# Six late modulation blocks: the sum over partitions as two fp32r products one round later, in place of one f32 product

### What does this kernel compute?

```python
def adaln_norm(x, c, g, w_ada, b_ada):
    mod = jax.nn.silu(c) @ w_ada + b_ada
    shift, scale, gate = jnp.split(mod, 3, axis=-1)
    h = rms_norm(x, g) * (1.0 + scale[:, None, :]) + shift[:, None, :]
    return h, gate[:, None, :]

def first_block(x, c, norm_g, ada_w, ada_b, nsa_w_in, ...):
    for i in range(DEPTH):
        h, gate = adaln_norm(x, c, norm_g[i], ada_w[i], ada_b[i])
        ...
        x = x + gate * y
    return rms_norm(x, final_g)
```

### What does the change do?

For the six blocks of the first layer's attention, the f32 tile is split into a high part (an ACT copy to fp32r) and a low part (tile minus high, on DVE), in unused columns of the first weight buffers. PE multiplies each by ones in fp32r and accumulates both in the bank. This pair no longer ends round p but stands in round p + 1, behind its scores and ahead of its turns. ACT casts in round p, between its exponentials and its near steps, and copies the result back at the start of round p + 1, ahead of its copies of the turned probabilities. DVE subtracts at the end of round p, behind its operations on the head outputs. The two blocks of the second layer's attention keep the f32 product; the other edits renumber the semaphore counts.

```diff
--- before.py
+++ after.py
@@ -455,9 +455,36 @@
                     ins = pe.matmul(bank[32 * k:32 * k + 32, :], cb[:, half * ADA_K + k, :], w[:, k, :], start=(half == half0), stop=(half == 1))
                 ins.then_inc(late["part"], 1)
 
+        def late_summed(c):
+            return 2 * c + 1 if c < LATE_NSA else LATE_NSA + c + 1
+
+        def late_taken(count):
+            return 2 * min(count, LATE_NSA) + max(count - LATE_NSA, 0)
+
+        late_hi, late_lo = whi[0][:, 2048:2048 + ADA_W], wlo[0][:, 2048:2048 + ADA_W]
+        late_ones = whi[0][:, 2048 + ADA_W:2048 + ADA_W + P]
+
+        def late_cast(act_, c):
+
+            if c == 0:
+                act_.copy(late_ones, ones[:])
+            act_.wait_ge(late["summed"], late_summed(c))
+            act_.copy(late_hi, late_dst[c]).then_inc(late["taken"], 1)
+
+        def late_lower(dve, c):
+
+            dve.wait_ge(late["taken"], 2 * c + 1)
+            dve.tensor_tensor(late_lo, late_dst[c], late_hi.bitcast(F32), ALU.subtract).then_inc(late["summed"], 1)
+
+        def late_full_parts(pe, c, bank):
+
+            pe.wait_ge(late["summed"], late_summed(c) + 1)
+            pe.matmul(bank[:], late_ones, late_hi, start=True, stop=False)
+            pe.matmul(bank[:], late_ones, late_lo, start=False, stop=True).then_inc(late["full"], 1)
+
         def late_full(pe, c, bank):
 
-            pe.wait_ge(late["summed"], c + 1)
+            pe.wait_ge(late["summed"], late_summed(c))
             pe.matmul(bank[:], ones[:], late_dst[c], start=True, stop=True).then_inc(late["full"], 1)
 
         def late_sum(dve, c, bank):
@@ -926,7 +953,7 @@
                 if behind is not None:
                     behind(p)
 
-        def att_act(act_, name, between=None, behind=None, summed=False):
+        def att_act(act_, name, between=None, behind=None, summed=False, ahead=None):
             n, b0 = len(att_jobs[name]), att_base[name]
 
             def copies(p):
@@ -939,6 +966,8 @@
                     act_.copy(probT[:, j % 4, :], TB[j % 2][:, 0:SW]).then_inc(att["turned"], 1)
 
             for p in range(n // 2 + 1):
+                if ahead is not None:
+                    ahead(p)
                 if p >= 1:
                     copies(p)
                 for i in (2 * p, 2 * p + 1):
@@ -1770,10 +1799,10 @@
                 elif p == 1:
                     compressed_scores()
                 elif p == 5:
-                    pe.wait_ge(late["taken"], 2)
+                    pe.wait_ge(late["taken"], late_taken(2))
                     compressed_turn()
                 elif p in OUT_AT:
-                    pe.wait_ge(late["taken"], sum(at < p for at in LATE_AT))
+                    pe.wait_ge(late["taken"], late_taken(sum(at < p for at in LATE_AT)))
                     compressed_out(OUT_AT.index(p))
                 elif p in LATE_AT:
                     c = LATE_AT.index(p)
@@ -1782,28 +1811,25 @@
                     else:
                         if p > OUT_AT[0]:
                             pe.wait_ge(nsa_s["cmp_summed"], sum(at < p for at in OUT_AT))
-                        pe.wait_ge(late["taken"], c)
+                        pe.wait_ge(late["taken"], late_taken(c))
                     late_parts(pe, c, G[3])
                 elif p == H:
                     turn_half(0, 0, out_ready, 1)
 
-            def nsa_after(p):
-
-                if p in LATE_AT:
-                    late_full(pe, LATE_AT.index(p), G[3])
-
             def nsa_mid(p):
 
                 if p == 2:
                     compressed_scores_turn()
+                elif p - 1 in LATE_AT:
+                    late_full_parts(pe, LATE_AT.index(p - 1), G[3])
 
             pe.wait_ge(mod1_loaded, 16)
             pe.wait_ge(nsa_s["v_ready"], NT + 1)
             def late_all_taken():
 
-                pe.wait_ge(late["taken"], LATE_NSA)
-
-            att_pe(pe, "nsa", nsa_behind, nsa_after, late_all_taken, nsa_mid)
+                pe.wait_ge(late["taken"], late_taken(LATE_NSA))
+
+            att_pe(pe, "nsa", nsa_behind, None, late_all_taken, nsa_mid)
 
             project_out(0, "nsa_out", (out_ready, 1), (out_ready, 2), "h1", norm_tiles(1))
 
@@ -1861,7 +1887,7 @@
             def dil_behind(p):
 
                 if p == 0:
-                    pe.wait_ge(late["taken"], LATE_NSA + 1)
+                    pe.wait_ge(late["taken"], late_taken(LATE_NSA + 1))
                 if p < 2:
                     weave_turn(pe, "dil", 2 * p)
                     weave_turn(pe, "dil", 2 * p + 1)
@@ -1880,7 +1906,7 @@
             pe.wait_ge(dil_s["v_ready"], NT + 1)
             def gate_taken():
 
-                pe.wait_ge(late["taken"], LATE)
+                pe.wait_ge(late["taken"], late_taken(LATE))
 
             att_pe(pe, "dil", dil_behind, dil_after, gate_taken)
             keep_busy(1, G[1])
@@ -2272,8 +2298,6 @@
                 if p == 5:
                     sc_e.wait_ge(nsa_s["cmp_turned"], 1)
                     sc_e.copy(pcT[:], G[3][0:8 * NCMP, :].rearrange("p (b c) -> p b c", b=4)).then_inc(nsa_s["cmp_taken"], 1)
-                if p in LATE_AT:
-                    late_take(sc_e, LATE_AT.index(p), G[3])
                 if p == H:
                     sc_e.wait_ge(hi_done, part0["nsa_out"] + 1)
                     high_out("nsa_out", 1, (0,))
@@ -2298,11 +2322,18 @@
             def item_quarters(i):
 
                 if i % 2 == 1:
+                    if i // 2 in LATE_AT:
+                        late_cast(sc_e, LATE_AT.index(i // 2))
                     near_quarters(i - 1)
                     near_quarters(i)
 
+            def late_block(p):
+
+                if p - 1 in LATE_AT:
+                    late_take(sc_e, LATE_AT.index(p - 1), G[3])
+
             sc_e.wait_ge(used, split0["nsa_in"] + NSA_C)
-            att_act(sc_e, "nsa", between=item_quarters, behind=late_copies)
+            att_act(sc_e, "nsa", between=item_quarters, behind=late_copies, ahead=late_block)
             project_out(0, "nsa_out", "nsa")
 
             def dil_high(b, j):
@@ -2883,6 +2914,8 @@
                     compressed_prob()
                 elif p in OUT_AT:
                     compressed_out(OUT_AT.index(p))
+                elif p in LATE_AT:
+                    late_lower(dve, LATE_AT.index(p))
                 elif p == 15:
                     dve.wait_ge(proj["nsa_in"]["taken"], 2 * NSA_C)
                     dve.wait_ge(nsa_s["cmp_added"], 4)
@@ -2907,7 +2940,7 @@
                 at = slice(half * OUT_K * OUT_W // 2, (half + 1) * OUT_K * OUT_W // 2)
                 ins = TT(out_low(1)[half], ring[:, (first["nsa_out"] + 1) % SLOTS, at], out_high(1)[half].bitcast(F32), ALU.subtract)
             ins.then_inc(lo_done, 1)
-            dve.wait_ge(late["taken"], LATE_NSA)
+            dve.wait_ge(late["taken"], late_taken(LATE_NSA))
 
             def norm_1(t):
                 if t == 1:
@@ -2991,7 +3024,7 @@
             turn_low(dve, "o1", only=0)
             share_group(2)
             turn_low(dve, "o1", only=1)
-            dve.wait_ge(late["taken"], LATE)
+            dve.wait_ge(late["taken"], late_taken(LATE))
             g_final = next_vec()
 
             def norm_2(t):
```

### What did one profiled run look like?

How to read it: one execution, slowest core, us unless ns; L and a number is a source line. 1 busy time by engine, 2 the same in 40 slices (tenths; PEclk the granted TensorE clock), 3 DMA queues, 4 the chain that set the end, 5 groups by cost and what they waited for, 6 DMA issues and landing times.

```text
span 976.1 us, 15145 instructions
## 1 busy us (share of the span) xinstructions
PE 948.2 (97%) x5586; PEld 792.1 (81%) x5586; DVE 643.6 (66%) x1180; ACT 478.9 (49%) x823; POOL 201.6 (21%) x188
## 2 busy tenths in 40 slices
PE   5999999999999999999999999999999999999996
PEld 2799666878886889878888888879997888888885
DVE  3657566875764775677766666676447776766665
ACT  1453578535445745583344444444558334444442
POOL 2015337203960401180000000010018100000001
PEclk9999999999999999999999999999999999999998
DMA  9865655434565256223465554535521446555541
GB/s 372 356 251 171 221 212 199 147 130 173 204 218 199 91 186 234 87 82 135 176 253 207 205 207 181 188 141 202 199 88 63 153 162 255 183 182 186 187 179 43
DMA packets 24103, 178.35 MB, mean 183 GB/s; under 512 B 3791, under 2 KB 4223, under 8 KB 7927
## 3 DMA queue, kind: packets, MB, share of 16 engines
q1 hardware_dynamic: 19840, 166.70, 46.0%
q0 software_dynamic: 2224, 8.94, 2.8%
q10 hardware_dynamic: 1991, 2.07, 0.8%
HBM read 176.65 MB, written 1.05 MB: 182 GB/s over the span
## 4 chain that ended last, share of the span: by engine, by line
PE 85%; DVE 9%; DMA 2%; ACT 2%; POOL 1%; issue 1%; SPq 0%; DVEq 0%; ACTq 0%; POOLq 0%
PE G L1323 12%; PE G L1324 12%; PE G L1325 12%; PE S L1443 8%; PE T L1443 8%; PE S L1442 4%; PE T L1442 3%; PE G L1567 2%; PE T L542 2%; PE G L1584 1%; PE G L1576 1%; PE T L637 1%; DVE wlo L2442 1%; DMA early<-in_ada_w 1%; PE G L455 1%
## 5 line engine op out<-in xcount | busy, mean ns | idle before, releaser
L2578 DVE TENSOR_TENSOR wlo<-ring,whi 128x2048 fp32r<-128x2048 f32 x88 | 154.4, 1759 | 88.3 <-ACT whi L2148 53.1
L1323 PE MATMUL G<-whi,hTh 128*128 128x308 f32 (+3 forms) x480 | 163.8, 341 | 0.5 <-DVE hTl L583 0.3
L1325 PE MATMUL G<-whi,hTl 128*128 128x308 f32 (+3 forms) x480 | 161.1, 336 | 0.0
L1324 PE MATMUL G<-wlo,hTh 128*128 128x308 f32 (+3 forms) x480 | 161.1, 336 | 0.0
L2442 DVE TENSOR_TENSOR wlo<-ring,whi 128x1024 fp32r<-128x1024 f32 (+3 forms) x66 | 105.1, 1631 | 65.1 <-ACT whi L1999 64.9
L1443 PE MATMUL S<-hT,whi 128*128 128x512 f32 x336 | 122.1, 397 | 0.0
L1443 PE MATMUL T<-hT,whi 128*128 128x512 f32 x336 | 120.7, 394 | 0.0
L1323 PEld LDWEIGHTS G<-whi,hTh 128*128 128x128 f32 x480 | 90.2, 188 | 11.3 <-DVE hTl L583 2.4
L2143 ACT CAST whi<-ring 128x2048 fp32r<-128x2048 f32 x44 | 83.9, 1907 | 26.3 <-PE S L1602 17.0
L1999 ACT CAST whi<-ring 128x1024 fp32r<-128x1024 f32 (+3 forms) x66 | 75.2, 1187 | 43.6 <-PE G L1325 30.1
L1324 PEld LDWEIGHTS G<-wlo,hTh 128*128 128x128 f32 x480 | 90.3, 188 | 5.6 <-issue 0.7
(11 more groups left out here) (426 smaller groups left out, 1873.9 us busy)
## 6 DMA issues: line engine op xcount, KB each, us to landing
ring<-in_ffn SPq DMA_DIRECT2D x44, 1536.0 KB, 6.4
ring<-in_dil_w_in SPq DMA_DIRECT2D x16, 1024.0 KB, 4.8
ring<-in_cd_w_in SPq DMA_DIRECT2D x10, 1232.0 KB, 5.3
ring<-in_ada_w SPq DMA_DIRECT2D x12, 1024.0 KB, 6.7
early<-in_ada_w SPq DMA_DIRECT2D x8, 1024.0 KB, 10.1
ring<-in_nsa_w_in SPq DMA_DIRECT2D x5, 1432.0 KB, 6.0
ring<-in_ab_w_in SPq DMA_DIRECT2D x4, 1440.0 KB, 6.6
vec<-in_vecs POOLq DMA_DIRECT2D x11, 512.0 KB, 5.3
```

Of the source, the lines that this page charges most:

```text
L1323: pe.matmul(out_, act_h, w_h, start=first_, stop=False)
L1324: pe.matmul(out_, act_h, w_l, start=False, stop=False)
L1325: return pe.matmul(out_, act_l, w_h, start=False, stop=last_)
L2578: TT(wlo[b][:, part], ring[:, b, part], whi[b][:, part].bitcast(F32), ALU.subtract).then_inc(st[what + "_lo"], 1)
```

### What were the times without the change?

| | |
|---|---|
| time, median of 3 runs | 978.63 us (977.47 to 978.66) |
| time of the profiled execution | 977.86 us |
| its span in the profile | 976.1 us |
| mean granted TensorE clock | 0.997 |
| PE busy | 948.2 us (97%) |
| DVE busy | 643.6 us (66%) |
| ACT busy | 478.9 us (49%) |
| POOL busy | 201.6 us (21%) |
| chain that ended last, share of PE | 85% |

### What did the forecast say?

PE's instruction order was taken to set the pace. Four blocks' delays of 1.2 to 3.6 us plus 0.6 and 0.7 from round 11 gave 2.5 to 4.9, less slack 2.6 us slower: 981.2 us, range 977.6 to 984.0.

### Did it help?

New time over old: 1.0085, so slower.

| | before | after |
|---|---|---|
| time, median | 978.08 us (977.47 to 978.66, 6 runs) | 986.69 us (982.76 to 988.93, 6 runs) |
| profiled execution, its time / span | 977.86 / 976.1 us | 986.63 / 984.7 us |
| mean granted TensorE clock of the profiled execution | 0.997 | 0.993 |
| PE busy | 948.2 us | 950.4 us |
| DVE / ACT busy | 643.6 / 478.9 us | 647.5 / 481.2 us |

The ratio is 1.0085, 95% interval 1.0063 to 1.0107: the change makes the kernel 8.6 us slower. The runs of after also spread more, and their time goes with the clock: 982.76 us at a mean clock of 0.998, 984.82 at 0.996, 986.63 and 986.76 at 0.993, 988.93 at 0.991 and 988.29 at 0.990.

A forecast was written before the change was run, and what follows sets the result against it.

The forecast's parts named there:

- PE's order sets the pace and the f32 product hardly waits: Between 110 and 180 us PE is almost never free; DVE's sum ends at 159.93, the full sum starts at 160.14.
- The pair costs 0.46 us in place of 0.97: In each of six blocks two products started 0.23 apart replace the 0.97 us product: 0.5 us less PE work.
- PE stalls for the low part, and turns come 0.3 to 0.9 us later per block: Low part ready at 161.7 to 162.3, PE's scores out at 161.0; turns at 162.2 to 162.8 instead of 161.96.
- Four blocks make 1.2 to 3.6 us: The delay of the turns, 0.3 to 0.9 us per block, added up over four blocks.
- From round 11 on, so in the fifth and sixth blocks, cast and subtract add 0.6 and 0.7 us: From round 11 the chain goes over ACT, GpSimd and DVE, so cast and subtract lengthen it by 0.6 and 0.7 us.
- Cast and subtract as added work on ACT and DVE: The cast takes ACT 0.59 us and the subtract DVE 0.69; both were counted into the chain from round 11 on.
- Some slack in ACT and DVE takes the sum of 2.5 to 4.9 down to 2.6 us: The summed delays, 2.5 to 4.9 us, less slack that ACT and DVE still have, leave the kernel 2.6 us slower.
- The strongest way to the other side, no stall and 975.7 us: DVE subtracts before PE finishes the scores, the tail has slack, six times 0.5 us return; faster by over 0.2%: chance 0.14.
- later bound: Low part ready at about 162.3, with the 0.80 us DVE operation in front; near 161.7 if that is short.

### Why was the prediction wrong?

The main cause: PE, which runs in order, now meets the two fp32r products (the pair) ahead of the turns of the next round, where their low part isn't ready. It waits 0.8 us or more in each of six blocks, 2.07 us in the fifth, and in that longest wait the TensorE clock drops to half for some 10 us. With PE given a small useless product in these waits the clock stayed up and the kernel took 983.11 us: 5.1 us of the loss are the waits (983.11 - 977.98, interval 3.1 to 6.4), and the other 3.5 us of the 8.6 are what the clock's fall adds, on the median. With the same products, cast and subtract, but the pair behind the turns, the kernel took 978.85 us against 977.91 before. With the fifth block alone spared its wait, a wait of 2.47 us came up in the sixth, the clock fell there, and the kernel took 986.61 us.

Point by point:

- *PE's order sets the pace and the f32 product hardly waits.* Right. With the f32 product moved to the new place, without cast and subtract, there was no wait and the kernel took 978.38 us.
- *The pair costs 0.46 us in place of 0.97.* Near: from its start to the turns it takes 0.57 us (154.71 to 155.28), so PE saves about 0.4 us.
- *PE stalls for the low part, and turns come 0.3 to 0.9 us later per block.* Right for the fourth block, where the turns start 4.78 us behind the parts (150.50 to 155.28) and before 4.29 (148.62 to 152.91): 0.49 us later. Behind them the compressed products, which wait for ACT's copy of the result (it ends at 156.06, they start at 156.12), and the values add another 0.2, so that two rounds take 9.69 us in place of 8.97. It doesn't hold for the fifth block, from whose times in the kernel before it was worked out: there the turns came 2.3 us later (6.69 behind the parts in place of 4.37). The sum has a slip too: turns at 162.2 to 162.8 in place of 161.96 are 0.2 to 0.8 us later, not 0.3 to 0.9.
- *Four blocks make 1.2 to 3.6 us.* Right: the lag grows from 0.21 us at the first block to 2.60 at the fifth, by 2.4 us.
- *From round 11 on, so in the fifth and sixth blocks, cast and subtract add 0.6 and 0.7 us.* This is the step that failed: 1.3 us were put in and 5.7 came. From the parts of the fifth block to the first product of the next stage the lag grew from 2.60 to 8.31 us. With the small products that kept the clock up it grew from 2.80 to 5.74, by 2.9. So the term left out two things. First DVE is slower and has more to do where the low part is made. In the fifth block the subtract took 1.48 us where 0.69 was put in: by the forecast the low part is there at most 4.7 us behind the start of the parts (162.3 - 157.59), and it was there after 5.4 (165.60 - 160.19). In the sixth, with the clock up, a product of 1.02 us and 1.08 us of other work stand ahead of the subtract. Second the sum took PE's durations at the full clock. At half of it PE needed 9.61 us from the fifth pair to the next block's parts, against 5.48 with the clock kept up; 1.4 of these 4.1 us come back in the sixth block, where PE then waits less.
- *Cast and subtract as added work on ACT and DVE.* Done as idle work beside the f32 product they left the kernel at 979.19 us, against 977.91 before and 978.38 without them: about 1 us for all six blocks. That this is near the 1.3 us of the forecast is chance, since those were for the last rounds alone. The loss comes from making PE wait for them.
- *Some slack in ACT and DVE takes the sum of 2.5 to 4.9 down to 2.6 us.* No row gave this slack, and there was none: with the clock up the kernel lost 5.1 us, more than the top of the sum.
- *The strongest way to the other side, no stall and 975.7 us.* It didn't come, even with the pair behind the turns. There PE was 0.94 us ahead of before by the fifth block, then waited 1.50 and 1.58 us for DVE in blocks five and six. The saving of PE time is real, but DVE is too late in those rounds to let it be kept.

The direction of the forecast was right; 981.2 us was 5.5 us short, and the top of the range was 984.0. With the clock kept up the time lay inside the range, at 983.11. A reader of the trace of before could have seen the first part. In the fifth block's round one of the three DVE operations ahead of the new subtract already took 0.80 us, beside a POOL add (159.90 to 161.17), and 0.17 in the rounds around it:

```profile
160.39 0.80 DVE L2844 TENSOR_TENSOR rden<-rden,gate 128x4 f32<-128x4 f32 x1
```

The prediction had these 0.80 us in its later bound, as an odd case, and gave the subtract, which comes right behind in the same round, its undisturbed 0.69. Not to ask what DVE shows where POOL works was the error in reading. The second part, the price of letting PE idle in a stage where it had been busy almost throughout, had no term at all.

The Trainium skill, page "TensorE: Matmul & The Clock Gate", Part 1 on the clock gate, says that PE's default is the half clock and that activity releases it. The trace agrees as far as it goes: the granted clock fell from 1.00 to 0.50 in the 2.07 us wait, and came back some 10 us later, when PE had been at work again for 9.5 us.

The Trainium skill, page "SBUF — State Buffer", section "SBUF: two separate sides", says that a GpSimd operation that reads SBUF and a VectorE operation with two SBUF inputs exclude each other from a shared pair of ports, and that the one that starts first has the pair for the whole instruction. The trace agrees for the subtract: in the fifth block it starts 0.33 us into a POOL add and takes 1.48 us in place of 0.69; in the third and fourth it starts 0.13 and 0.14 us ahead of POOL's adds and takes 0.69, and the two adds take 3.05 and 3.04 us in place of 2.63. The long subtract came again in the fifth block of each run that had it there. That the ports are the reason is argued from this order of starts and not shown; no run took the POOL add away.

### What carries over to other kernels?

Splitting an f32 product into high and low parts saves time on TensorE only if the low part is there when TensorE comes to it: count the longer chain (sum, cast, subtract, and what stands ahead of them in order) against the work that TensorE has until then, and put the pair behind that work. Here even that only brought the time back to that of before, and gained nothing. Count for each block separately, since one block with a busier VectorE can cost more than all others. A forecast for a stage in which TensorE is never idle should have a term for the clock: a wait put into it may cost its own length and some microseconds at half clock after it, and such a cost moves from place to place when one wait is repaired.

### What did the runs show of the hardware?

- In the kernel after, a wait of 2.07 us was followed by about 10 us at half clock. That cost 4.1 us up to the next block, of which 2.6 were left at the next stage. With the fifth block spared the same came with a wait of 2.47 us in the sixth.
- The clock fell 1.35 us into the wait of 2.07 us (PE idle from 163.59, the fall at 164.94), but waits of 1.50 and 1.58 us, with the pair behind the turns, left it at 1.00. So the length of one wait alone doesn't tell from these traces whether the clock falls.
- The spread of a kernel's times can go with the clock: six runs of after went from 982.76 us at a mean clock of 0.998 to 988.93 us at 0.991, while before, 0.997 in its trace, stayed within 977.47 to 978.66. With the small products in the waits four runs stayed within 982.56 to 984.20, at 0.997 and 0.998. Only one run of each kernel has a trace, so where the clock fell in the others isn't known.
- A DVE subtract of 128x512 in f32 took 0.69 us alone and 1.47 to 1.48 us when it started inside a POOL add of two SBUF tensors. The other way round, two POOL adds took 3.05 us in place of 2.63 when the subtract (144.27) started just ahead of them (144.40). A DVE product of only 128x4 took 0.17 us alone and up to 1.02 us when it started inside a POOL add.
